# Retention, first head: the v projection goes by pairs of token tiles, with the weight units inside

**Profile.** How to read it: one execution, slowest core, us unless ns; L and a number is a source line. 1 busy time by engine, 2 the same in 40 slices (tenths; PEclk the granted TensorE clock), 3 DMA queues, 4 the chain that set the end, 5 groups by cost and what they waited for, 6 DMA issues and landing times.

```text
span 1746.3 us, 21252 instructions
## 1 busy us (share of the span) xinstructions
PE 1660.4 (95%) x7260; PEld 1338.3 (77%) x7260; DVE 876.8 (50%) x1317; ACT 583.1 (33%) x779; POOL 740.2 (42%) x342
## 2 busy tenths in 40 slices
PE   6999899899899999999998999999999899999997
PEld 4785577777787888888877888788887688888886
DVE  7899887878567333333374272451734511111114
ACT  4424342244524322222243342332424332222233
POOL 4799132454244444444344233333322344444442
PEclk9999899999999999999999999999999899999998
DMA  7542264375375555555442222222211132222221
GB/s 295 181 173 80 73 227 178 123 247 196 109 240 198 196 202 182 191 206 178 172 147 84 71 85 95 65 79 83 84 60 60 67 103 96 97 96 96 97 75 58
DMA packets 65293, 233.37 MB, mean 134 GB/s; under 512 B 7248, under 2 KB 7248, under 8 KB 64976
## 3 DMA queue, kind: packets, MB, share of 16 engines
q1 hardware_dynamic: 65232, 232.56, 38.6%
HBM read 230.43 MB, written 2.10 MB: 133 GB/s over the span
## 4 chain that ended last, share of the span: by engine, by line
issue 62%; POOL 32%; DVE 3%; PE 2%; ACT 1%; POOLq 1%; DMA 0%; DVEq 0%; ACTq 0%
POOL w_lo L455 28%; POOL cv_acc L498 2%; PE bank L1394 1%; POOL cv_y L480 1%; PE bank L1395 1%; PE bank L1396 1%; POOL diag L492 1%; POOL sq L492 1%; DVE mods_ring L1009 1%; DVE cv_acc L1009 0%; POOLq L454 0%; POOLq L516 0%; DVE mod L1017 0%; DVE ssum L1046 0%; ACT x L863 0%
## 5 line engine op out<-in xcount | busy, mean ns | idle before, releaser
L455 POOL TENSOR_TENSOR w_lo<-w_raw,w_hi 128x1024 fp32r<-128x1024 f32 x272 | 663.6, 2445 | 963.2 <-ACT w_hi L531 941.2
L1394 PE MATMUL bank<-h_hi,w_hi 128*128 128x512 f32 x1344 | 532.4, 396 | 19.5 <-POOL w_lo L455 13.2
L1395 PE MATMUL bank<-h_lo,w_hi 128*128 128x512 f32 x1344 | 526.0, 391 | 0.0
L1396 PE MATMUL bank<-h_hi,w_lo 128*128 128x512 f32 x1344 | 525.5, 391 | 0.0
L531 ACT ACTIVATE w_hi<-w_raw 128x1024 fp32r<-128x1024 f32 x268 | 281.6, 1052 | 265.8 <-PE bank L1396 252.1
L1394 PEld LDWEIGHTS bank<-h_hi,w_hi 128*128 128x128 f32 x1344 | 253.9, 189 | 84.2 <-POOL w_lo L455 17.0
L1395 PEld LDWEIGHTS bank<-h_lo,w_hi 128*128 128x128 f32 x1344 | 253.9, 189 | 54.1 <-issue 2.0
L1396 PEld LDWEIGHTS bank<-h_hi,w_lo 128*128 128x128 f32 x1344 | 253.9, 189 | 53.6
L1394 PE MATMUL bank<-f_hi,w_hi 128*128 128x512 f32 x624 | 246.7, 395 | 14.4 <-POOL w_lo L455 7.5
L1395 PE MATMUL bank<-f_lo,w_hi 128*128 128x512 f32 x624 | 246.1, 394 | 0.0
L1396 PE MATMUL bank<-f_hi,w_lo 128*128 128x512 f32 x624 | 244.2, 391 | 0.0
(11 more groups left out here) (211 smaller groups left out, 1466.3 us busy)
## 6 DMA issues: line engine op xcount, KB each, us to landing
mods_ring<-w_mods_in SPq DMA_DIRECT2D x152, 512.0 KB, 6.0
w_raw<-ff_in_in SPq DMA_DIRECT2D x88, 512.0 KB, 3.3
w_raw<-ret_in SPq DMA_DIRECT2D x64, 512.0 KB, 3.3
w_raw<-ff_out_in SPq DMA_DIRECT2D x32, 512.0 KB, 3.2
w_raw<-cv_ab_in SPq DMA_DIRECT2D x16, 512.0 KB, 5.4
w_raw<-ff_tail_in SPq DMA_DIRECT2D x16, 384.0 KB, 3.1
w_raw<-cv_g_in SPq DMA_DIRECT2D x8, 512.0 KB, 3.3
w_raw<-cv_out_in SPq DMA_DIRECT2D x8, 512.0 KB, 3.4
```

Of the source, the lines that this page charges most:

```text
L455: pool.tensor_tensor(w_lo[:, s, :], w_raw[:, s, :], w_hi[:, s, :].bitcast(F32), ALU.subtract).then_inc(lo_done, 1)
L1394: pe.matmul(out, w_h, m_h, start=start, stop=False)
L1395: pe.matmul(out, w_h, m_l, start=False, stop=False)
L1396: return pe.matmul(out, w_l, m_h, start=False, stop=stop)
```

**Old kernel.**

| what | value |
|---|---|
| median of three runs | 1747.82 us (1746.68 to 1748.67) |
| the profiled execution, its own time | 1748.11 us |
| its span in the profile | 1746.3 us |
| mean granted TensorE clock | 0.979 of full speed |
| TensorE matmul busy | 1660.4 us (95%) |
| VectorE, ScalarE, GpSimd busy | 876.8, 583.1, 740.2 us |
| waits of TensorE for the rotation's reads (line 1294), 924 to 1010 us | 4.9 us, once |

**Computes.**

```python
def retention_mixer(h, w_in, w_out, log_g_fwd, log_g_bwd):
    proj = h @ w_in                      # h: 512 x 1024
    q, k, v, g = jnp.split(proj, ...)    # 4 heads; q, k: 256 wide a head, v, g: 512 wide a head
    q = rotary(heads(q, dk), pos)
    k = rotary(heads(k, dk), pos) * (dk ** -0.5)
    v = heads(v, dv)
    y_fwd = chunk_retention(q, k, v, log_g_fwd, True)
    y_bwd = flip(chunk_retention(flip(q), flip(k), flip(v), log_g_bwd, False))
    y = y_fwd + y_bwd                    # then normalised over each head
    return (jax.nn.silu(g) * y) @ w_out
```

**Patch.** The first head's v gets a function of its own, `first_v`. It multiplies token tiles 0 and 1 by units 0 and 1, then by units 2 and 3, then tile 2 by all units, then tile 3 by all. `unit_used` is raised for each unit in the pass over tile 3. ScalarE's side follows that order: for the first head the refills of slots 0 to 2 stand behind the copies of tiles 0, 1 and 2. The other heads are as before, and the number of matmuls is the same.

```diff
             def v_and_scores(h, n, first_refill):
 
-                for s in range(first_refill, 3):
+                for s in range(first_refill if n else 3, 3):
                     refill(f"v{n}", s, h, UH)
                 for j in range(4):
                     if j < 3:
                         act.wait_ge(v_done, 3 * h + (3 * n + j + 1))
                     else:
+                        for s in range(first_refill, 3 if n == 0 else first_refill):
+                            refill(f"v{n}", s, h, UH)
                         wait_unit(act, f"v{n}", 3, h, UH)
                     act.activation(v_hi[:, j, :], bank[j][:], ACT.Copy).then_inc(vh_ready, 1)
                 refill(f"v{n}", 3, h, UH)
...
+            def first_v():
+
+
+                for toks, units in (((0, 1), (0, 1)), ((0, 1), (2, 3)), ((2,), range(SLOTS)), ((3,), range(SLOTS))):
+                    for tok in toks:
+                        if units[0] == 0:
+                            bank_ready("v0", tok)
+                        for u in units:
+                            if tok == 0:
+                                unit_ready("v0", u)
+                            for k in (2 * u, 2 * u + 1):
+                                cols, w = slice(tok * P, (tok + 1) * P), slice(k % 2 * DV, (k % 2 + 1) * DV)
+                                last = three(bank[tok][:], h_hi[:, k, cols], h_lo[:, k, cols], w_hi[:, u, w],
+                                             w_lo[:, u, w], k == 0, k == DC - 1)
+                            if tok == 3:
+                                last.then_inc(unit_used, 1)
+                        if tok < 3 and units[-1] == SLOTS - 1:
+                            last.then_inc(v_done, 1)
...
             four_tiles("qk0", 0, h_hi, h_lo, ready=h_part(4))
-            v_units(0, 0, range(4))
+            first_v()
             scores(0, 0)
```

**After the run.** The edit hardly moved the run time (-0.49%).

The changed kernel takes 1740.53 us (median of 8 runs, 1738.4 to 1744.54), the one before 1748.24 us in the same comparison (8 runs, 1746.68 to 1756.11). The ratio is 0.9951, with a 95% interval of 0.9938 to 0.9964, which is 8.6 us of 1747.8 us (6.3 to 10.8). The profiled execution took 1740.72 us with a span of 1738.9 us, 7.4 us less than before. The mean granted clock is 0.979 as before, and TensorE has as many matmuls, 7260. The added lines push the rest of the program down by two, so line 1396 of the changed kernel is line 1394 of the one before, and likewise for the others.

A forecast was written before the change was run, and what follows sets the result against it. TensorE was taken to bound the kernel where the change acts, except for one hole. Removing 5.07 us idle and 1.57 us of half pace gave 1747.8 - 6.6 = 1741.2 us; forecast 1741.3 us, range 1740.2 to 1743.2.

The forecast's parts named there:

- The hole: First head's v: TensorE waits for bank 2 after twelve matmuls, 5.30 us where 0.227 was due, 5.07 us lost.
- half pace: Matmuls behind that wait in v: seven steps take 3.16 us instead of 1.59, another 1.57 us lost.
- The units are wanted sooner: In v, unit 3 is wanted after 30 matmuls, at about 935.7; GpSimd has its low part at 932.8.
- The units are handed back in a bunch: Four units given back in v's last 5.4 us; their successors' low parts end near 950 to 958, in time.
- The prediction's rival: Low parts beside VectorE's work stretch; gate and result wait longer than the gain, ending at 1749 us; no separate chance given.
- Sum: 1747.8 - 6.6 = 1741.2 us: Whole kernel: 1747.8 us before, less both losses in v, 6.64 us; 1741.3 us was forecast.
- everything outside v: Rest of the kernel: no work added; from 957 TensorE has no gap, so a shift forward is kept.
- the base: Time of the kernel before the change, taken as 1747.8 us, from which the gain was subtracted.

**Why the prediction was right in its mechanism and too narrow in its range.**

**The main cause.** TensorE no longer stands still in the first head's v. Before, it asked for bank 2 after twelve matmuls and lost 5.07 us, until VectorE had read it for the rotation of k, and then ran a stretch at half clock. The changed order asks for the bank after 48 matmuls, 2.5 us after it is free. V went from 28.44 us to 21.76 us, 6.68 us less. With the wait put back into the new order and nothing else changed, the kernel took 1750.14 us, ratio 0.9997 (0.9986 to 1.0007) to the one before: no gain is left. This accounts for about 7 of the 8.2 to 9.6 us that four comparisons measured; the rest is open, as said at the end of this section.

**The hole, forecast as 5.07 us idle and 1.57 us of half pace, together 6.64 us.** Right for the two traces (6.68 us). One reading was off, without harm to the sum: the prediction had the wait end when VectorE had read banks 2 and 3. TensorE started again at 936.67, and the last read of bank 3 ran until 937.22 (936.54 + 0.68); the read that ended the wait is that of bank 2 (line 1294). The clock's part was shown by itself: with matmuls on a spare bank in the hole, the wait for the bank was as long, but the granted clock behind it was 1.00 instead of 0.50, and v took 27.00 us. The window of the kernel before, from the end of the wait until the pace is back (the granted clock is the third number from the end):

```profile
936.70:939.80 3.10, 3.10 (x7) 2.45 (x8) 2.50 (x4) 0.63 (x1) 0.00 (x0) 0.50 0.02 5
```

0.50 is 1.2 GHz of the two levels, 1.2 and 2.4 GHz. The Trainium skill, in "TensorE: Matmul & The Clock Gate", Part 1, says that an idle array is gated to half of its clock pulses and that activity lifts this. The traces agree: 0.50 behind the hole, 1.00 with the hole filled. But 1.57 us is one draw of this term: worked out as v's length over 21.76 us less the idle time, or from the rows of the pace, the half pace cost 1.57, 1.71, 1.64 and 2.29 us behind four such holes, and 1.76 us behind one of only 2.38 us, where bank 2 was asked for after 24 matmuls. In three kernels with the hole of 5.1 us v took 28.44, 28.55 and 29.14 us, on average 6.95 us more than 21.76.

**The units are wanted sooner, and stand in time.** Right: unit 3's low part was ready at 932.08 and wanted at 934.90.

**The units are handed back in a bunch, with no harm.** Right: GpSimd made the four low parts in one run from 947.18 to 957.14, and behind v TensorE was without a gap in the windows to 990 us. The prediction's rival was that this bunch and VectorE's work slow each other until the gate and the result wait, for an end at 1749 us. The slowing is real (one subtraction took 2.11 us, where one without GpSimd beside it took 0.68) and lies off the path; the end at 1749 us did not come about. The Trainium skill, in "GPSIMD Engine Reference", section Specifications, says that GpSimd shares its SBUF interfaces with VectorE and names VectorE's instructions with two SBUF inputs among those that contend. It is those that stretched here, while VectorE's reads of a bank with one SBUF tensor stayed at 0.69 us.

**ScalarE's part.** The prediction took it as given and priced nothing for it. It pays nothing clear of noise alone (ratio 0.9995, 0.9985 to 1.0004), but without it the scores come 1.38 us later, as they wait for bank 0. The kernel then took 1743.48 us where the full change took 1741.68; the intervals overlap, and it is the trace that shows the wait.

**The step that failed: "Sum: 1747.8 - 6.6 = 1741.2 us", with a range that began at 1740.2.** The measured median, 1740.53 us, is 0.8 us under the forecast, but the ratio of 0.9951 puts the gain at 8.6 us (6.3 to 10.8), so that from 1747.8 us the end is 1739.3 us, below the range. Three further comparisons gave 0.9953, 0.9945 and 0.9945, so 8.2 to 9.6 us. The sum took the half pace at its lowest value: with the average of the three kernels above, v gives 6.95 us and not 6.6. It also put everything outside v at nothing, and there about 2 us more came in. And it took the base, three runs within 2 us, as known: later medians of the same kernel were 1748.24, 1748.96, 1749.90 and 1751.12 us. That the median lies inside the range all the same is luck: the kernel before had 1748.24 us in the same comparison, 0.4 us over the base that the sum took, and this hides a part of the gain.

**The other 2 us, which stay open.** They are not chance of one comparison. Over all four comparisons, 24 executions of the changed kernel took 1741.0 us on average and 73 of the kernel before 1749.9 us, 8.9 us more (9.3, 7.3, 9.4 and 9.5 us one by one). From the scatter of the executions I estimate twice the standard error of this at 0.9 us, which leaves out 6.95. The quickest executions are 7.4 us apart (1738.40 and 1745.81), but the longer ones are rarer in the changed kernel: 4 of 24 took over 1743 us, against 35 of 73 over 1750 us. The traces do not show why. Behind v nothing differs: from the scores to the end of the span it is 788.1 to 789.3 us in all eleven traces of the two kernels and of those with a part of the change altered. Ahead of v all these kernels have the same program, and v starts anywhere between 927.31 and 933.48 us; in the four traces of the changed kernel at 928.64 us on average, in the two of the kernel before at 928.09 us, in the five others at 931.77 us. So the scatter ahead of v is large enough to hold the 2 us, and the place is argued by elimination; that the changed kernel starts v earlier is not shown, and no run tells what would make it so.

A part of the scatter is the clock. Two traces, each in the window from 200 to 210 us, far ahead of the change; the first is the kernel before, the second the one with the wait put back:

```profile
200.00:210.00 10.00, 10.00 (x58) 8.63 (x57) 6.22 (x14) 5.48 (x9) 1.05 (x1) 1.00 0.01 2
```

```profile
200.00:210.00 10.00, 10.00 (x45) 8.32 (x46) 6.19 (x13) 3.40 (x7) 0.00 (x0) 0.81 0.01 2
```

At a granted clock of 0.81 TensorE gets 45 matmuls through where it otherwise gets 58: at 0.227 us each, these 13 are 3 us. VectorE's rows at both ends of the stretch confirm it, again first the kernel before, then the one with the wait put back:

```profile
186.75 1.28 DVE L1118 TENSOR_TENSOR cv_acc<-bank,cv_acc 128x512 f32<-128x512 f32 x2
...
230.93 1.21 DVE L961 CUSTOM_DVE_ANT_0 mods_ring<-mods_ring,c_all 128x1024 f32<-128x1024 f32 x1
```

```profile
185.67 1.29 DVE L1120 TENSOR_TENSOR cv_acc<-bank,cv_acc 128x512 f32<-128x512 f32 x2
...
232.99 1.21 DVE L963 CUSTOM_DVE_ANT_0 mods_ring<-mods_ring,c_all 128x1024 f32<-128x1024 f32 x1
```

The same work takes 44.2 us in the one and 47.3 us in the other, 3.1 us more.

**What to carry to other kernels.**

When the next product needs a PSUM bank that another engine is still reading, let it do as much as it can on the free banks first, as far as the weights are there; here 48 matmuls instead of twelve were worth the wait of 5.1 us and 1.6 to 2.3 us of half clock behind it. Price such a hole on TensorE at its length plus that stretch: a hole shortened from 5.1 to 2.4 us still paid for the stretch in full, while one of 1.4 us, with only ScalarE's part of the change left out, paid for its length alone. These are single traces; where a hole begins to cost clock was not measured between 1.4 and 2.4 us. Whoever moves the last use of the weights must move the refills in the other engine's program too, or its copies of the result come late. And set the range of a forecast from several traces and comparisons: here the same hole cost 6.7 to 7.4 us in three traces of v, and the whole program gained 8.2 to 9.6 us in four comparisons.

**What the runs showed of the hardware that was not expected.**

- A hole of 2.4 us on TensorE was followed by a stretch of half clock that cost 1.76 us, as much as behind holes of 5.1 to 5.8 us (1.57 to 2.29 us).
- A hole of 1.4 us on TensorE was followed by none: the granted clock stayed at 1.00. The same holds for a wait of 5.31 us that was filled with 4.45 us of matmuls.
- The same program takes up to 6 us more or less for its first 930 us from one execution to the next, 3 us of it in one stretch where the granted clock was 0.81 instead of 1.00; three runs within 2 us did not show this.
